# Turning the feed-forward's inner values on VectorE and GpSimd instead of TensorE

**Profile.** How to read it: one execution, slowest core, us unless ns; L and a number is a source line. 1 busy time by engine, 2 the same in 40 slices (tenths; PEclk the granted TensorE clock), 3 DMA queues, 4 the chain that set the end, 5 groups by cost and what they waited for, 6 DMA issues and landing times.

```text
span 267.6 us, 4217 instructions; the slowest of 8 cores (266.7 to 267.6 us)
## 1 busy us (share of the span) xinstructions
PE 260.2 (97%) x1662; PEld 227.3 (85%) x1662; DVE 184.4 (69%) x318; ACT 141.4 (53%) x224; POOL 31.3 (12%) x46
## 2 busy tenths in 40 slices
PE   8899999999999999999999999999999999999991
PEld 8788888899977877878889999889889988999980
DVE  1766434696799999985200559497886896878863
ACT  3766374835015657738720753492664357545733
POOL 1104400547080000030000030000000000000000
PEclk9999999999999999999999999999999999999997
DMA  5999999979411424209999599918999999994002
GB/s 123 314 250 258 297 290 323 337 237 320 127 48 38 152 78 154 83 6 271 283 336 320 206 309 311 300 32 239 317 312 334 317 324 335 338 309 158 0 0 78
DMA packets 19043, 59.29 MB, mean 222 GB/s; under 512 B 2000, under 2 KB 4432, under 8 KB 18384
## 3 DMA queue, kind: packets, MB, share of 16 engines
q1 hardware_dynamic: 18736, 58.75, 70.7%
q10 hardware_dynamic: 288, 0.27, 0.3%
HBM read 58.49 MB, written 0.52 MB: 221 GB/s over the span
## 4 chain that ended last, share of the span: by engine, by line
PE 95%; DMA 2%; ACT 1%; issue 0%; DVE 0%; SPq 0%; DVEq 0%; ACTq 0%
PE psum L571 39%; PE psum L577 16%; PE psum L809 15%; PE psum L641 7%; PE psum L778 6%; PE psum L699 3%; PE psum L738 3%; PE psum L673 2%; DMA x_raw<-in_xT 2%; PE psum L838 1%; PE psum L685 1%; PE psum L720 0%; PE psum L609 0%; PE psum L874 0%; PE psum L676 0%
## 5 line engine op out<-in xcount | busy, mean ns | idle before, releaser
L1297 DVE TENSOR_TENSOR val_lo<-val_raw,val_hi 128x1024 fp32r<-128x1024 f32 (+1 forms) x24 | 26.0, 1132 | 25.7 <-ACT val_hi L1062 25.7
L809 PE MATMUL psum<-x1g,gate_w 128*128 128x130 f32 x352 | 41.3, 276 | 0.0
L809 PEld LDWEIGHTS psum<-x1g,gate_w 128*128 128x128 f32 x352 | 40.6, 191 | 0.4
L571 PE MATMUL psum<-w_hi,x_hi 128*128 128x512 f32 x64 | 26.2, 409 | 0.0
L577 PE MATMUL psum<-x_hi,w_hi 128*128 128x512 f32 x64 | 24.6, 392 | 0.7 <-ACT x_hi L913 0.7
L571 PE MATMUL psum<-w_hi,x_lo 128*128 128x512 f32 x64 | 25.1, 392 | 0.0
L571 PE MATMUL psum<-w_lo,x_hi 128*128 128x512 f32 x64 | 25.0, 390 | 0.0
L577 PE MATMUL psum<-x_lo,w_hi 128*128 128x512 f32 x64 | 25.0, 390 | 0.0
L577 PE MATMUL psum<-x_hi,w_lo 128*128 128x512 f32 x64 | 24.9, 390 | 0.0
L1062 ACT ACTIVATE val_hi<-val_raw 128x1024 fp32r<-128x1024 f32 (+1 forms) x24 | 21.6, 976 | 0.0
L1271 DVE TENSOR_TENSOR_SCAN keep<-keep 128x1024 f32<-128x1024 f32 (+1 forms) x9 | 20.3, 2254 | 0.2 <-ACT keep L970 0.2
(11 more groups left out here) (176 smaller groups left out, 510.3 us busy)
## 6 DMA issues: line engine op xcount, KB each, us to landing
gate_w<-in_gate_w SPq DMA_DIRECT2D x22, 512.0 KB, 10.6
val_raw<-in_val_w SPq DMA_DIRECT2D x5, 2048.0 KB, 14.3
own_w<-in_own_w SPq DMA_DIRECT2D x10, 512.0 KB, 15.6
down_raw_a<-in_down_w SPq DMA_DIRECT2D x10, 512.0 KB, 6.6
down_raw_b<-in_down_w SPq DMA_DIRECT2D x10, 512.0 KB, 8.1
x_raw<-in_xT SPq DMA_DIRECT2D x16, 256.0 KB, 7.5
wk_raw<-in_wk SPq DMA_DIRECT2D x8, 256.0 KB, 8.0
xn_a<-in_xn SPq DMA_DIRECT2D x4, 512.0 KB, 8.3
```

The costliest lines, as they stand in the source:

```text
L571: ins = mm(dst, lhs[a], rhs[b], start=(first and n == 0), stop=(last and n == 2), **check)
L809: ins = mm(bank[4 + m % 2][:, i * 256:i * 256 + EXT], gate_w[:, (f + i) % TT, k, :], x1g[:, k, :], start=(k == 0 and i == 0), stop=(k == K ...
L1297: tt(val_lo[:, k, 0:n], val_raw[:, g % 2, k, 0:n], val_hi[:, k, 0:n].bitcast(F32), ALU.subtract).then_inc(s["val_low"], 1)
```

**Timings so far.**

| what | value |
|---|---|
| median of 3 runs | 270.65 us (270.08 to 270.74) |
| the profiled execution, span | 267.6 us |
| granted TensorE clock, cores | 0.993 to 0.999 |
| PE, DVE, ACT, POOL busy, share of the span | 97%, 69%, 53%, 12% |
| waits of PE from 165 us on | none recorded |
| successive groups' transposes start (PE) | 190.76, then 18.53 us later |
| DVE waits in one group | 0.70 us and 0.26 us for ACT's parts, 2.01 us for the high part of the value weights |
| DVE waits for PE near the end | 0.70 us at 246.06, 0.18 us at 250.62 |
| one split of 128x1024 (DVE), start to start | about 1.14 us |
| POOL, two dependent operations | the first 0.41 us from 75.18, the next starts at 75.67 |

**Computes.**

```python
h2 = rmsnorm(x, norm2_g)
val, gate = split(h2 @ ffn_up)                  # 1024 -> 2 x 2816
gate = gelu(causal_dwconv(gate, ffn_dw_w, ffn_dw_b))   # width 3, along the rows
x = x + (val * gate) @ ffn_down                 # 2816 -> 1024
out = rmsnorm(x, final_g)
```

**Modification.** For the first five groups VectorE transposes the 512 scaled values in 32x32 blocks (`val_turn`), and sixteen GpSimd copies, each waiting for the one before, carry the blocks to their partitions (`val_moves`), into a tile in SBUF from which VectorE multiplies. The last group keeps its two TensorE transposes. The loads of `pw` and `pool_bd` share one semaphore.

```diff
@@ -210,6 +211,8 @@
             down_raw_b = sb(w, "down_raw_b", [P, 2, D])
             val_rows = sb(w, "val_rows", [P, BANK])
             inner = sb(w, "inner", [P, GRP, P])
+            val_turned = sb(w, "val_turned", [P, BANK])
+            valT = sb(w, "valT", [P, GRP, P])
         aT = sb(ctx, "aT", [P, HEADS, TT, EXT])
         with ExitStack() as w:
             w_raw = sb(w, "w_raw", [P, W_RING, D_ATTN])
...
@@ -560,6 +563,25 @@
                 tt(x1sq[:, 2 * b:2 * b + 2, 0:EXT], x1T[:, 2 * b:2 * b + 2, :], x1T[:, 2 * b:2 * b + 2, :],
                    ALU.mult).then_inc(s["x1_squared"], 1)
 
+            def val_moves(g):
+                n = len(group_tiles(g))
+                if g > 0:
+                    pool.wait_ge(s["inner_done"], g)
+                else:
+                    pool.wait_ge(s["x1_squared"], KT // 2)
+                pool.wait_ge(s["val_turns"], g + 1)
+                turned = val_turned[:, 0:n * P].rearrange("p (f b r) -> p f b r", b=BLOCKS, r=HROWS)
+                for t in range(BLOCKS):
+                    for b in range(BLOCKS):
+                        at = g * BLOCKS ** 2 + t * BLOCKS + b
+                        if at > 0:
+                            pool.wait_ge(s["valT_moved"], at)
+                        nc.gpsimd.tensor_copy(valT[HROWS * b:HROWS * (b + 1), 0:n, HROWS * t:HROWS * (t + 1)],
+                                              turned[HROWS * t:HROWS * (t + 1), :, b, :]).then_inc(s["valT_moved"], 1)
+
+            for g in range(NG - 1):
+                val_moves(g)
+
 
         @block.tensor
         def _(pe):
...
@@ -828,13 +850,10 @@
                                 [w[:, k, 0:n] for w in (val_hi, val_lo)], k == 0, k == KT - 1)
                 ins.then_inc(s["val_ready"], 1)
 
-            def val_transposes(g):
-                pe.wait_ge(s["val_scaled"], g + 1)
-                if g == 0:
-                    pe.wait_ge(s["col_set"], 1)
-                else:
-                    pe.wait_ge(s["inner_done"], g)
-                for n in range(len(group_tiles(g))):
+            def last_val_transposes():
+                pe.wait_ge(s["val_scaled"], NG)
+                pe.wait_ge(s["col_set"], 1)
+                for n in range(len(group_tiles(NG - 1))):
                     ins = nc.tensor.transpose(bank[7][:, n * P:(n + 1) * P], val_rows[:, n * P:(n + 1) * P], ident)
                 ins.then_inc(s["valT_ready"], 1)
...
@@ -859,12 +878,8 @@
             pe.wait_ge(s["rstd2_ready"], 1)
             mm(bank[7][:, 0:1], rstd2[:, HALO:], consts[:, 0, 0:1], start=True, stop=True).then_inc(s["col_ready"], 1)
             for g in range(NG - 1):
-                if g > 0:
-                    val_transposes(g)
                 if g + 1 < NG - 1:
                     gate_pair(2 * g + 2)
-                if g == 0:
-                    val_transposes(0)
                 val(g + 1)
                 if g + 1 < NG - 1:
                     gate_pair(2 * g + 3)
...
@@ -878,7 +893,7 @@
                     if f == GRP * g and g == NG - 3:
                         gate_pair(2 * NG - 2)
                     if f == GRP * g + 1 and g == NG - 2:
-                        val_transposes(NG - 1)
+                        last_val_transposes()
 
 
             pe.wait_ge(s["inner_low"], NG)
...
@@ -1096,6 +1111,8 @@
                 act.wait_ge(s["val_ready"], g + 1)
                 if g == 0:
                     act.wait_ge(s["col_set"], 1)
+                else:
+                    act.wait_ge(s["val_turns"], g)
                 A(val_rows[:, 0:n], bank[6][:, 0:n], ACT.Copy, scale=rstd2_col[:]).then_inc(s["val_scaled"], 1)
 
             def inner_high(g):
...
@@ -1348,11 +1365,23 @@
                 tt(inner_lo[:, g % 2, 0:n, :], inner[:, 0:n, :], inner_hi[:, g % 2, 0:n, :].bitcast(F32),
                    ALU.subtract).then_inc(s["inner_low"], 1)
 
+            def val_turn(g):
+                n = group_cols(g)
+                dve.wait_ge(s["val_scaled"], g + 1)
+                if g > 0:
+                    dve.wait_ge(s["valT_moved"], g * BLOCKS ** 2)
+                nc.vector.transpose(val_turned[:, 0:n], val_rows[:, 0:n]).then_inc(s["val_turns"], 1)
+
             def inner_out(g):
                 n = len(group_tiles(g))
-                dve.wait_ge(s["valT_ready"], g + 1)
+                if g < NG - 1:
+                    dve.wait_ge(s["valT_moved"], (g + 1) * BLOCKS ** 2)
+                    src = valT
+                else:
+                    dve.wait_ge(s["valT_ready"], 1)
+                    src = bank[7].rearrange("p (f n) -> p f n", n=P)
                 dve.wait_ge(s["gelu_done"], (GRP * g + n) // 2)
-                tt(inner[:, 0:n, :], bank[7].rearrange("p (f n) -> p f n", n=P)[:, 0:n, :], hidden[:, g % 2, 0:n, :],
+                tt(inner[:, 0:n, :], src[:, 0:n, :], hidden[:, g % 2, 0:n, :],
                    ALU.mult).then_inc(s["inner_done"], 1)
 
             dve.wait_ge(s["rstd2_ready"], 1)
...
@@ -1361,6 +1390,7 @@
             dve.wait_ge(s["col_ready"], 1)
             nc.vector.tensor_copy(rstd2_col[:], bank[7][:, 0:1]).then_inc(s["col_set"], 1)
             val_low(1)
+            val_turn(0)
             for g in range(NG - 2):
                 if g > 0:
                     inner_out(g)
...
@@ -1372,6 +1402,7 @@
                     inner_low(g)
                 gate_taps(2 * g + 2)
                 val_low(g + 2, (0, 1))
+                val_turn(g + 1)
                 gate_taps(2 * g + 3)
                 val_low(g + 2, (2, 3))
             gate_taps(2 * NG - 2)
```

More of the change, by code:

```diff
@@ L47 @@
 HKEYS = S - P
+BLOCKS = P // HROWS
 EPS = 1e-6
@@ L226, in build @@
             col_ready col_set gate_ready gate_read taps_done gelu_done val_high val_low val_ready val_scaled
-            valT_ready inner_done inner_high inner_low down_high down_low down_done
+            val_turns valT_moved valT_ready inner_done inner_high inner_low down_high down_low down_done
             y_ready fin_squared fin_part fg_halved y_gained fin_root fin_rstd act_step dve_step pool_step""".split()
@@ L234, in build @@
         dma = {}
-        for name, slots in (("vecs", 1), ("consts", 1), ("gains", 1), ("small", 2), ("x", X_SLOTS),
+        for name, slots in (("vecs", 1), ("consts", 1), ("gains", 1), ("small", 1), ("x", X_SLOTS),
                             ("wk", KT), ("wv", W_SLOTS), ("xn", TT), ("own", OWN_SLOTS), ("wout", KT),
@@ L423, in _ @@
             load("small", 0, pw[:], io["conv_pw"])
-            load("small", 1, pool_bd[:], io["pool_bd"])
+            load("small", 0, pool_bd[:], io["pool_bd"])
             def load_gate(f):
@@ L710, in pool_maps @@
                 pe.wait_ge(s["pool_mean"], 4)
-                pe.wait_ge(dma["small"][1], 16)
+                pe.wait_ge(dma["small"][0], 32)
                 mm(side_bank(f"POOL{i}"), pool_bd[:, i, :], win_a[:, i, PTAIL - EXT:],
@@ L717, in pointwise @@
                 pe.wait_ge(s["swish_done"], 2)
-                pe.wait_ge(dma["small"][0], 16)
+                pe.wait_ge(dma["small"][0], 32)
                 for k in range(2):
```

**Predicted.** TensorE bounds the kernel before, VectorE after: 3.4 us of transposes plus 6.5 us of waits, less about 0.9 us of vanishing waits, end the low part at 261.7; its matmul starts 8.4 us later, giving 279.0 us, between 273.0 and 286.5.

**Outcome.** Run time went up by 7.8%.

| | before | after |
|---|---|---|
| median of 5 runs, us | 270.50 (269.75 to 270.74) | 291.38 (290.83 to 292.28) |
| ratio to before | | 1.0781, 95% interval 1.0763 to 1.0798 |
| span of the profiled execution, us | 267.6 | 289.8 |
| busy PE, DVE, ACT, POOL | 97%, 69%, 53%, 12% | 92%, 65%, 49%, 23% |
| granted TensorE clock, mean by core | 0.993 to 0.999 | 0.968 to 0.981 |

Two executions in which the cores of one die ran at a lower granted clock, one of the first kernel under the experiments (308.08 us) and one of the kernel before beside it (293.76 us), are left out of the times and ratios.

The account below looks back on a forecast made before the run.

Parts of the forecast that it names:

- The 2.15 us that TensorE saves do not shorten the kernel, as VectorE sets the end: TensorE, first five groups: removed transposes save 2.15 us, its whole possible gain; VectorE's cycle, about 20 us, becomes longer than TensorE's.
- Five block transposes at 0.68 us, 3.4 us in all: VectorE's queue: one 512-column block transpose per group, 0.68 us each like the multiply of that size, 3.4 us for five.
- A copy takes 0.37 us: GpSimd's chain of sixteen copies: 289 ns cast plus 0.08 us between dependent operations, 0.37 us a copy, 5.9 us a group.
- instead of 6.5: VectorE's waits for copies: 1.7 us in each of groups 1 to 3, 1.4 in group 0, none in group 4; 6.5 us.
- Nothing else on VectorE gets slower: VectorE's other work beside the copies: no slowdown term; only block transposes, 3.4 us, and waits, 6.5 us, are added.
- What follows the last full group's low part on VectorE stays unchanged: End of kernel: the matmul needing that low part starts 8.4 us later, and the tail behind it follows unchanged.
- The forecast's rival with slower copies, 0.5 us each and 287 us: GpSimd's copies: at 0.5 us each the kernel takes 287 us; called likelier than faster copies, no chance of its own.

Follow-up runs that it names:

- the first kernel under the experiments: Against the kernel after: TensorE's transposes put back to feed the multiply, block transposes and 80 copies still made but unread; 276.38 us, ratio 1.0241.

**Why the prediction missed the size.**

The main cause of the measured time is that VectorE waits 15.3 us for GpSimd's copies, and that these are slow because they read SBUF while VectorE runs splits that take both operands from SBUF. With the copies replaced by fills that read nothing, those waits were 4.8 us and the kernel took 278.52 us instead of 291.38.

The forecast had the outline of this right: VectorE becomes the limit, because its queue gets a block transpose per group and then has to wait for sixteen linked GpSimd copies before it can multiply. It did not have what the two engines do to each other. It put the loss at 8.4 us and the kernel at 279.0; measured were 20.9 us.

**The 2.15 us that TensorE saves do not shorten the kernel, as VectorE sets the end: right.** With the copies left out and TensorE's transposes gone, the kernel took 273.22 us, 1.3% more than the kernel before; TensorE waited 2.94 us for VectorE at the end.

**Five block transposes at 0.68 us, 3.4 us in all: right within 0.25 us.** The next operation started 0.63 us after each, 3.15 us in all.

**A copy takes 0.37 us: right for a copy left alone** (0.29 us long, the next starting 0.35 us after its start), **wrong for the chain.** This is the step that failed. The forecast took the length of a GpSimd operation from a cast 1.1 us into the span, when VectorE ran nothing, and took for granted that the copies pass beside VectorE's work. They don't: a copy that met one of VectorE's 128x1024 splits, which have both operands in SBUF, ran until that split was over, 1.17 to 1.37 us. In groups 1 to 3 this made the chain 7.75 us and the wait 3.33 us, not 1.7; in group 0, where four such splits stand between, 9.00 and 4.37 us, not 1.4; in group 4, where the forecast had no wait, 0.89 us. Together that is 15.3 us instead of 6.5, and this excess of 8.8 us is the main part of the 12.4 us by which the prediction was short.

The Trainium skill states this rule in "SBUF — State Buffer", section "Who interferes with whom": a VectorE instruction with two SBUF inputs contends with a GpSimd instruction that reads SBUF, and not with one that only writes it. The trace agrees on both halves: copies up to 1.37 us long, fills no longer than 0.40 us beside the same splits.

**Nothing else on VectorE gets slower (the forecast had no term for it, and gave no reason): wrong, 1.6 us.** The interference goes both ways. The four later tap operations after the turn took 1.34 us with copies beside them and 1.13 us without, and a pair of splits 2.44 against 2.35 us. From the end of the turn to the multiply's due time that is 0.29 us in each of groups 1 to 3, 0.22 us in group 0 and 0.47 us in group 4 (stretches of the two timelines subtracted).

**What follows the last full group's low part on VectorE stays unchanged: wrong, 2.2 us on the slowest core.** That low part started 19.96 us later (271.97 against 252.01), but the span grew by 22.2 us. TensorE had idled 3.80 us before it, and its next twelve matmuls ran at half the clock, 0.43 instead of 0.23 us apart. On six of the other cores fewer of them did, and the tail grew by about 1 us. That the clock is what costs here is shown by the kernel with the block transpose ahead of two splits: behind equal waits of 2.65 us the same tail took 18.1 us on a core at the half clock and 15.1 us on one at the full clock. Filling the wait with matmuls that nothing reads took the kernel to 290.05 us, 1.0 to 2.0 us less, but in that kernel the clock was 0.81 at the end, for a reason that stays open. The idle times earlier in the stage had such slow stretches too, but there VectorE sets the pace.

Put together, in the profiles: 3.15 us of transposes, 15.3 of waits and 1.6 of slower work, less 0.88 us of waits for TensorE that vanish, make 19.2 us of the 19.96 by which the low part started later; 0.6 us of the rest was there before the first transpose (the first splits after the gate taps began at 173.92 and not 173.35). The 2.2 us of the tail come on top and give the 22.2 us by which the slowest core's span grew. These sums go by that pair of spans; the median time of the runs grew by 20.9 us.

How much hangs on someone waiting is shown by the kernel in which TensorE's transposes feed the multiply again and all block transposes and copies run unread: 276.38 us. The other 14.5 us or so appear only when VectorE has to wait for the copies.

**The forecast's rival with slower copies, 0.5 us each and 287 us: the right direction.** The mean copy with its gap took 0.48 us in groups 1 to 3 and 0.56 in group 0. What was still missing in that case was mainly the slower work on VectorE and the tail.

**What to carry to other kernels.**

Before work goes to an engine that looks idle, look at what it shares with the busy one: count the busy engine's operations with two SBUF operands in the window in which the moved work must finish, and let one reading GpSimd operation through for each. This is shown for operations of 1.2 us; beside VectorE's short ones of 0.34 us a copy took 0.28 to 0.46 us. Starting earlier helps only by the operations that don't collide (2.75 us more for the copies moved the kernel from 291.4 to 285.9 us, not under 281). And if TensorE is made to wait just before the end, price its next matmuls at the lower clock on the slowest core: behind waits of 2.65 to 3.8 us eight to twelve of them were slow there, in every kernel here whose wait was not filled.

**What was not expected of the hardware.**

GpSimd is not slowed evenly but operation by operation: in one chain of equal copies most take 0.29 us and those beside a split 1.17 to 1.37 us. When VectorE never stopped for them, the sixteen copies took up to 11.8 us, twice the 5.6 us estimated for them alone (16 times 0.35).

After the first long wait of TensorE (4.9 us, at 190 us) the granted clock was back at 1.00 from 205 us on in the kernel after, but stayed at 0.81 from then on in the kernel with the added matmuls, which differs only 80 us later. In both, VectorE set the pace there, so the level cost little; why it differed is open.
